# Every second weight chunk up to w_brb issued from GpSimd's queue, in a decoder layer on eight cores

## The edit

Chunks of odd number from 7 up to the first of w_brb (117 chunks) are issued from GpSimd, with a semaphore of its own for each ring buffer; all others stay with SyncE. GpSimd's loads stand in its program ahead of its other work. Who waits for a chunk waits on the semaphore of the queue that brings it.

```diff
+ONE_QUEUE_FROM = CHUNK_OF["light", min(i for i, l in enumerate(LIGHTS) if l.kind == "brb")]
+
+def by_gpsimd(n):
+    return n % 2 == 1 and RING <= n < ONE_QUEUE_FROM
+
+FULL_OF = []
+for _n in range(N_CHUNKS):
+    _before = [m for m in range(_n % RING, _n, RING) if by_gpsimd(m) == by_gpsimd(_n)]
+    FULL_OF.append(("gpsimd" if by_gpsimd(_n) else "sync", _n % RING, 16 * (len(_before) + 1)))
...
-        full = [sem(f"ring_full{i}") for i in range(RING)]
+        full = {by: [sem(f"ring_full_{by}{i}") for i in range(RING)] for by in ("sync", "gpsimd")}
...
                 def load(n, source):
+                    if by_gpsimd(n):
+                        return
                     if n >= RING:
                         sp.wait_ge(used, USED_OF[n - RING])
-                    sp.dma_start(ring[n % RING][:, 0:source.shape[-1]], source).then_inc(full[n % RING], 16)
+                    sp.dma_start(ring[n % RING][:, 0:source.shape[-1]], source).then_inc(full["sync"][n % RING], 16)
...
+                def load(n, source):
+                    if by_gpsimd(n):
+                        pool.wait_ge(used, USED_OF[n - RING])
+                        pool.dma_start(ring[n % RING][:, :], source).then_inc(full["gpsimd"][n % RING], 16)
+
+                for event in PLAN:
+                    n = CHUNK_OF.get(event, 0)
+                    if event[0] == "heavy" and HEAVIES[event[1]][0] not in ("ka", "dt"):
+                        kind, j = HEAVIES[event[1]]
+                        load(n, weights[kind][j])
+                    if event[0] == "light":
+                        l = LIGHTS[event[1]]
+                        for u in range(l.chunks):
+                            load(n + u, weights[l.kind][l.part, u])
...
                 def wait_chunk(n):
-                    pe.wait_ge(full[n % RING], 16 * (n // RING + 1))
+                    by, slot, count = FULL_OF[n]
+                    pe.wait_ge(full[by][slot], count)
...
-                        act.wait_ge(full[n % RING], 16 * (n // RING + 1))
+                        by, slot, count = FULL_OF[n]
+                        act.wait_ge(full[by][slot], count)
```

## What the kernel has to compute

```python
def hybrid_mixer(n, w_in, ...):
    u = n @ w_in
    u_a, u_b, u_c, u_g = jnp.split(u, [A_IN, A_IN + B_IN, A_IN + B_IN + SSD_IN], axis=-1)
    y_a = short_conv_mixer(u_a, conv_a_w) @ w_branch_a
    y_b = stick_breaking_attention(u_b) @ w_branch_b
    y_c = mamba2_ssd(u_c, ...) @ w_branch_c
    g_a, g_b, g_c = jnp.split(jax.nn.sigmoid(u_g), 3, axis=-1)
    return (g_a * y_a + g_b * y_b + g_c * y_c) @ w_out

def reference(x, ...):
    h = x
    h = h + hybrid_mixer(rmsnorm(h, norm_mix_w[0]), ...)
    h = h + peer_ffn(rmsnorm(h, norm_ffn_w[0]), peer_w_query[0], peer_sub_keys[0], peer_down[0], peer_up[0])
    return rmsnorm(h, final_norm_w)
```

## The kernel as it stood

| what | before |
|---|---|
| time, median of three | 1249.89 us (1248.49 to 1264.91) |
| time of the profiled execution | 1247.18 us |
| its span on the slowest core (all: 1231.6 to 1245.3) | 1245.3 us |
| TensorE matmul busy | 960.0 us (77%) |
| VectorE, ScalarE, GpSimd busy | 450.5, 303.8, 72.0 us |
| moved by DMA, mean rate | 408.50 MB, 328 GB/s |
| share of the 16 DMA engines: SyncE's queue (q1), GpSimd's (q0) | 81.9%, 15.9% |
| chain that ended last: DMA, TensorE, ScalarE | 46%, 43%, 5% |

### Profiler output for the unedited kernel

The page is one execution under the profiler, slowest core; times in us unless marked ns, Lnnn a source line. Parts: engine busy times, 40 slices in busy tenths (PEclk is TensorE's granted clock), DMA queues, the critical chain, the costliest instruction groups (busy, mean ns, idle before and its releaser), DMA issues.

```text
span 1245.3 us, 13748 instructions; the slowest of 8 cores (1231.6 to 1245.3 us)
## 1 busy us (share of the span) xinstructions
PE 960.0 (77%) x5672; PEld 531.4 (43%) x5672; DVE 450.5 (36%) x786; ACT 303.8 (24%) x388; POOL 72.0 (6%) x79
## 2 busy tenths in 40 slices
PE   4697998968998899798998989766676674455555
PEld 2274646535766566565674657311111321011010
DVE  3233323212545455454454546210000032653332
ACT  3223212222534343435253423100000041000000
POOL 0000000000000000000000000000000023343310
PEclk9799999988999899899998999865555675685555
DMA  9999999999999999999999999999999989999997
GB/s 283 337 318 337 332 328 334 336 333 314 338 332 338 339 326 332 336 320 334 332 337 339 316 327 332 337 338 334 334 336 335 339 288 331 333 338 330 340 337 242
DMA packets 56653, 408.50 MB, mean 328 GB/s; under 512 B 6288, under 2 KB 6288, under 8 KB 7312
## 3 DMA queue, kind: packets, MB, share of 16 engines
q1 hardware_dynamic: 47088, 339.50, 81.9%
q0 software_dynamic: 9216, 67.11, 15.9%
q10 hardware_dynamic: 288, 1.03, 0.3%
HBM read 407.35 MB, written 0.26 MB: 327 GB/s over the span
## 4 chain that ended last, share of the span: by engine, by line
DMA 46%; PE 43%; ACT 5%; DVE 3%; issue 3%; another core or an unknown queue 1%; POOL 0%; POOLq 0%; DVEq 0%; ACTq 0%
PE heavy_sum L622 25%; PE front L622 14%; DMA ring<-w_v 9%; DMA ring<-w_x 9%; DMA ring<-peer_up,expert_u 8%; DMA ring<-w_brc 7%; DMA ring<-w_out 5%; ACT w_hi L984 4%; DMA ring<-peer_down,expert_u 3%; DMA ring<-w_brb 3%; PE side L622 3%; DMA ring<-w_query 1%; DMA x_then_values<-window 1%; DVE xc L1358 0%
## 5 line engine op out<-in xcount | busy, mean ns | idle before, releaser
L622 PE MATMUL heavy_sum<-n_parts,w_hi 128*128 128x512 f32 x960 | 262.9, 432 | 65.2 <-ACT w_hi L984 65.2
L622 PEld LDWEIGHTS heavy_sum<-n_parts,w_hi 128*128 128x128 f32 x960 | 196.5, 210 | 116.9 <-issue 74.2
L622 PE MATMUL front<-ring,n_own 128*32 128x512 f32 (+1 forms) x1216 | 181.3, 615 | 28.5 <-DMA ring<-w_z 10.0
L1126 DVE TENSOR_TENSOR w_lo<-ring,w_hi 128x2048 fp32r<-128x2048 f32 x56 | 128.4, 2292 | 165.7 <-ACT w_hi L984 164.8
L984 ACT ACTIVATE w_hi<-ring 128x2048 fp32r<-128x2048 f32 x56 | 106.7, 1906 | 91.1 <-DMA ring<-w_v 59.1
L622 PEld LDWEIGHTS heavy_sum<-n_parts,w_lo 128*128 128x128 f32 x896 | 114.8, 191 | 4.5
L622 PE MATMUL heavy_sum<-n_parts,w_lo 128*128 128x256 f32 x896 | 116.1, 282 | 0.0
L942 ACT ACTIVATE parts<-front 128x512 f32<-128x512 f32 x74 | 43.6, 589 | 268.3 <-PE front L622 268.3
L622 PEld LDWEIGHTS front<-ring,n_own 128*32 128x32 f32 (+1 forms) x1216 | 47.6, 118 | 132.5 <-issue 84.9
L622 PE MATMUL front<-ring,z_and_y 128*32 128x512 f32 x256 | 60.1, 1032 | 33.9 <-DMA ring<-w_brc 33.9
L622 PEld LDWEIGHTS front<-constants_sb,parts 128*128 128x128 f32 x464 | 68.0, 224 | 29.9 <-issue 23.4
(11 more groups left out here) (235 smaller groups left out, 686.8 us busy)
## 6 DMA issues: line engine op xcount, KB each, us to landing
ring<-w_x SPq DMA_DIRECT2D x40, 1024.0 KB, 15.4
ring<-w_z SPq DMA_DIRECT2D x32, 1024.0 KB, 15.4
ring<-w_brc SPq DMA_DIRECT2D x32, 1024.0 KB, 20.2
ring<-w_q SPq DMA_DIRECT2D x16, 1024.0 KB, 19.8
ring<-w_v SPq DMA_DIRECT2D x16, 1024.0 KB, 12.3
ring<-w_k SPq DMA_DIRECT2D x16, 1024.0 KB, 13.3
ring<-w_c SPq DMA_DIRECT2D x16, 1024.0 KB, 13.3
ring<-w_hid SPq DMA_DIRECT2D x16, 1024.0 KB, 15.1
```

The lines of the kernel that those rows point to most:

```text
L622: return nc.tensor.matmul(o, l, r, start=start, stop=stop, skip_group_check=True)
L1126: v.tensor_tensor(rest, whole, w_hi[d % 2][:, :].bitcast(F32), ALU.subtract).then_inc(lo_done, 1)
```

## Expected

The prediction took the kernel up to w_brb to be bound by its weight stream through the 16 DMA engines. From 1250 us, minus 4 for filled idle time, plus 2 for later landings, it forecast 1248 us, between 1228 and 1270.

## On the chip

Slower: a run takes 0.78% more time than it did.

| what | before | after |
|---|---|---|
| median of 12 runs each | 1251.07 us (1245.73 to 1264.91) | 1262.54 us (1256.15 to 1268.39) |
| ratio, 95% interval | | 1.0078 (1.0047 to 1.0109) |
| time of the profiled execution | 1247.18 us | 1264.61 us |
| its span, slowest core (all cores) | 1245.3 us (1231.6 to 1245.3) | 1262.8 us (1249.4 to 1262.8) |
| mean rate | 328 GB/s | 324 GB/s |

The change costs 0.8%, and its interval excludes 1. The profiled execution after is 2 us above its median.

What follows compares the result with a forecast made beforehand.

Steps and rivals of the forecast that it cites:

- What bounds the stretch: Up to w_brb: the weight stream bounds the kernel, limited by the same 16 DMA engines, neither queue by itself.
- The gain of about 4 us: Between 60 and 800 us: a second queue fills idle engines, rate rises to 336 GB/s, giving back about 4 us.
- Lateness of up to one chunk: In the ring: two chunks share the engines, so the older of a pair lands up to 3.2 us later.
- The 2 us allowed for it: Cost of later landings in the ring: 15.4 us between issue and landing covers most, leaving 2 us.
- The other side named: Uncovered lateness: half of 56 dense chunks hold TensorE and the ring 1.6 us each, about 1292 us; slower by over 2%: 0.16.

Runs made afterwards that it cites:

- the second measurement: The change unedited, run once more on another chip against the kernel before: 1246.46 us against 1227.52, ratio 1.0143 (1.0103 to 1.0182).

## Afterwards

### Why the prediction was wrong

**The main cause.** Chunks on two queues still land nearly in the order of use, but unevenly, often in pairs: the needed one comes late, by up to a chunk, with its neighbour, which nobody can use yet, just behind it. TensorE waits, and the ring of 7 runs empty behind two dense chunks in a row (a dense pair). With the same 117 chunks on GpSimd's queue in a row, the kernel took 1.0000 of before; with every second one, on the same chip, 1.0143.

**What bounds the stretch: right.** The prediction said that the stream of weights does, with the 16 engines and neither queue as the limit. With all 234 of these chunks issued from GpSimd, on another chip, its queue kept the stream at 334 GB/s with a DMA share of 0.99. The Trainium skill, page "DMA: Bandwidth & Descriptors", section "Issuing engines are not separate DMA queues", says that DMAs from any issuer run on the same 16 engines and interleave, and that several issuers save issue time only; the trace agrees: with both queues at work the stretch from 60 to 800 us moved 321 GB/s, with SyncE's alone 331.

**The gain of about 4 us: wrong.** It was to come from a second queue that fills what one leaves idle. There was nothing to fill: the DMA share of that stretch had been 1.00, so its 331 against the 336 GB/s elsewhere was not idle time. With the change the rate fell to 321 GB/s. Why a busy stream moved 331 and not 336 stays open.

**Lateness of up to one chunk: the mechanism right.** The prediction said that the older of a pair lands up to one chunk (3.2 us) later. The median time from issue to landing of the w_x chunks went from 15.4 to 16.4 us (SyncE) and 17.6 us (GpSimd). Of one dense pair the first took 17.7 us instead of 12.6, of which some 3 us are for one more chunk ahead of it, with its neighbour 1.6 us behind instead of 3. The Trainium skill, page "DMA: Bandwidth & Descriptors", section "Queues, rings and completion order", says that an engine goes round the queues that have work, a packet at a time; the trace agrees: when the first of that pair was there, about three quarters of the other's packets had started.

**The 2 us allowed for it: the step that failed.** The prediction took the 15.4 us between issue and landing for reserve. They are not. They say how many chunks stand ahead in the queue, and those are what must last while a dense pair holds TensorE, 12.5 us in the place looked at before the change and 14.8 after, and frees only one buffer half-way. Holding one queue to 6 chunks ahead instead of 7 made the kernel 2.36% slower, so the ring had no slack. By the ratios the change cost 9.8 us when first measured (0.78% of 1251) and 17.6 us on the chip of the second measurement (1.43% of 1228), where 2 us had been allowed. The gaps in the stream, counted from the packets, tell the same without the ratios: 13.6 us a core on average in the first profile after, against 0.8 before. A late start also costs more than itself: after an idle time of 5.38 us the first 16 matmuls of a dense chunk took 6.15 us instead of 3.89, at a granted clock of 0.67 instead of 1.00, which frees the buffers later still.

The sign was there before the change: SyncE waited 443.5 us in 56 waits for dense chunks, about 8 us each and up to 12.9, besides the 449.8 us in 256 waits for light ones that the prediction named.

**The other side named: right in kind, too large.** "Lateness isn't covered" was priced at 1292 us, with half of 56 dense chunks late by 1.6 us each. On one core the gaps came to 15.5 us, most of it in 9 gaps, and not to 28 times 1.6 us.

**The sum.** It gave 1250 - 4 + 2 = 1248 us. With the gain struck out and the 13 us by which the gaps grew in place of the 2, it is 1263, against 1262.54 measured; the 13 us are a mean over the cores and the time is that of the slowest, so the closeness is in part luck. That the measured time lies within the stated 1228 to 1270 us shows the width of the range: the change was to give back 2 us and cost 10 to 12.

**Open.** All 234 chunks on GpSimd's queue cost 0.42% (0.19 to 0.65%), while 117 in a row, on another chip, cost nothing that can be measured. What that remainder is was not tried.

### What to carry to other kernels

When a stream is bound by the DMA engines and is used in order through a ring, keep it on one queue: a second one added no rate here and spread the engines over chunks that weren't needed yet. Read a ring's reserve not from the median time to landing but from the stretch in which the consumer frees least, here two dense chunks, 12 to 15 us with one buffer freed; the quick test is to take one chunk of look-ahead away. If a load has to go to another queue, move consecutive chunks, not every second one.

### What the hardware showed that was not expected

- GpSimd's queue carried plain loads of 1 MB as well as SyncE's: 117 in a row gave a ratio of 1.0000 (0.9976 to 1.0023). Its issue took 0.53 us against 0.33 us on SyncE, which at that ratio was hidden. All 234 of them cost 0.42% (0.19 to 0.65%), for a reason that was not found.
- How the chunks alternate matters more than how many move: two in a row on each queue instead of one left the number the same, and the fastest run was 2.2% above before, against 0.8 to 1.4% for every second one, each against the kernel before on the same chip.
- The kernel before ran at 1251, 1235 and 1228 us (medians) in the three sets of runs, the last two on different chips, so only ratios within a set can be compared.
